# Hybrid decoder layer on one core: the first loads are regrouped over two queues, and the page numbers and index pages are loaded later

### What does this kernel compute?

```python
q, k, v, iq, ik, iw, p = split_proj(x, w_in)          # one projection, 2048 -> 4168
score = sum_h w[t,h] * relu(iq[t,h] . ik[s])          # the indexer, 8 heads of 64
_, idx = lax.top_k(score, topk)                       # sparse attention over the best keys
phys = page_table[idx // PAGE_SIZE]                   # sample keys lie in pages of 128
a = sparse_attend(q, cache_k[phys], cache_v[phys])
m = pooled_means(p) @ w_pool * pool_scale
x = layer_norm(ALPHA * x + concat(a, m) @ w_out)
x = layer_norm(ALPHA * x + conv_ffn(x, w_up, w_down))
```

### What was edited?

Four edits, all in the first 30 us of the program:

- The two halves of chunk 0 are issued from ScalarE's queue, ahead of its first activation, and no longer from SyncE's.
- Chunk 2 and its two blocks of `x` are loaded, rounded and used in halves, as chunks 0 and 1 are. The halves take the semaphores `half_in` a second time, so SyncE waits for the first use of each before it issues.
- Between chunks 0 and 1 TensorE runs 2 fillers in place of 6.
- The page numbers are loaded behind all of this on SyncE's queue, and GpSimd's loop over the index pages waits for `x_high` 8 in place of 2.

```diff
             sp.dma_start(x_raw[:, 0, :], xT[:, 0:T]).then_inc(half_in[0], 16)
-            sp.dma_start(raw[:, 0, 0:CW], w_iq[:, 0, 0:CW]).then_inc(half_in[1], 16)
             sp.dma_start(x_raw[:, 1, :], xT[:, T:2 * T]).then_inc(x_in[0], 16)
-            sp.dma_start(raw[:, 0, CW:2 * CW], w_iq[:, 0, CW:2 * CW]).then_inc(raw_in[0], 16)
-            sp.dma_start(pt_sb[:], pages).then_inc(pages_in, 16)
...
-            load_x(2)
-            load_chunk(2)
+            sp.wait_ge(half_in[0], 16)
+            sp.dma_start(x_raw[:, 4, :], xT[:, 4 * T:5 * T]).then_inc(half_in[0], 16)
+            sp.wait_ge(half_in[1], 16)
+            sp.dma_start(raw[:, 2, 0:CW], w_iq[:, 2, 0:CW]).then_inc(half_in[1], 16)
+            sp.dma_start(x_raw[:, 5, :], xT[:, 5 * T:6 * T]).then_inc(x_in[2], 16)
+            sp.dma_start(raw[:, 2, CW:2 * CW], w_iq[:, 2, CW:2 * CW]).then_inc(raw_in[2], 16)
             load_x(3)
+            sp.dma_start(pt_sb[:], pages).then_inc(pages_in, 16)
...
             chunk_by_block(0, SL_IQ, 0, 0, x_late, NQ, first_blocks)
-            keep_busy(6)
+            keep_busy(2)
             chunk_by_block(1, SL_IQ, 2, 0, x_late, NQ, first_blocks)
-            for c in range(2, 8):
+            chunk_by_block(2, SL_IQ, 4, 0, x_late, NQ, first_blocks)
+            for c in range(3, 8):
...
             pool.wait_ge(pages_in, 16)
-            pool.wait_ge(x_high, 2)
+            pool.wait_ge(x_high, 8)
...
+            act.dma_start(raw[:, 0, 0:CW], w_iq[:, 0, 0:CW]).then_inc(half_in[1], 16)
+            act.dma_start(raw[:, 0, CW:2 * CW], w_iq[:, 0, CW:2 * CW]).then_inc(raw_in[0], 16)
             act.wait_ge(half_in[0], 16)
...
-            for c in range(2, 8):
+            act.wait_ge(half_in[0], 32)
+            act.activation(x_hi[:, 4], x_raw[:, 4], ACT.Copy).then_inc(half_x_hi, 1)
+            act.wait_ge(lo_done, 2)
+            act.dma_start(raw[:, 1, :], weight_chunk(RING + 1)).then_inc(raw_in[1], 16)
+            act.wait_ge(half_in[1], 32)
+            act.activation(w_hi[:, 2, 0:CW], raw[:, 2, 0:CW], ACT.Copy).then_inc(half_w_hi, 1)
+            act.wait_ge(x_in[2], 16)
+            act.activation(x_hi[:, 5], x_raw[:, 5], ACT.Copy).then_inc(x_high, 1)
+            act.wait_ge(raw_in[2], 16)
+            act.activation(w_hi[:, 2, CW:2 * CW], raw[:, 2, CW:2 * CW], ACT.Copy).then_inc(hi_done, 1)
+            for c in range(3, 8):
```

More of the change, by code:

```diff
@@ L1648, in _ @@
                               ALU.subtract).then_inc(lo_done, 1)
-            for c in range(2, 8):
+            dve.wait_ge(half_x_hi, 3)
+            dve.tensor_tensor(x_lo[:, 4], x_raw[:, 4], x_hi[:, 4].bitcast(f32), ALU.subtract).then_inc(half_x_lo, 1)
+            dve.wait_ge(half_w_hi, 3)
+            dve.tensor_tensor(w_lo[:, 2, 0:CW], raw[:, 2, 0:CW], w_hi[:, 2, 0:CW].bitcast(f32),
+                              ALU.subtract).then_inc(half_w_lo, 1)
+            dve.wait_ge(x_high, 3)
+            dve.tensor_tensor(x_lo[:, 5], x_raw[:, 5], x_hi[:, 5].bitcast(f32), ALU.subtract).then_inc(x_low, 1)
+            dve.wait_ge(hi_done, 3)
+            dve.tensor_tensor(w_lo[:, 2, CW:2 * CW], raw[:, 2, CW:2 * CW], w_hi[:, 2, CW:2 * CW].bitcast(f32),
+                              ALU.subtract).then_inc(lo_done, 1)
+            for c in range(3, 8):
                 x_rest(c)
```

### What does the profiler show before the change?

How to read it: one execution, slowest core, us unless ns; L and a number is a source line. 1 busy time by engine, 2 the same in 40 slices (tenths; PEclk the granted TensorE clock), 3 DMA queues, 4 the chain that set the end, 5 groups by cost and what they waited for, 6 DMA issues and landing times.

```text
span 1317.1 us, 25374 instructions
## 1 busy us (share of the span) xinstructions
PE 1294.1 (98%) x9676; PEld 1207.0 (92%) x9676; DVE 788.5 (60%) x1305; ACT 600.9 (46%) x981; POOL 189.5 (14%) x303
## 2 busy tenths in 40 slices
PE   9999999999999999999999999999999999999995
PEld 9988777776669999999999999999999999999995
DVE  5658877774437798765565566556556545443434
ACT  4443322343334566654554565455456333333434
POOL 4510000013210030110010001001000500120202
PEclk9999999999999999999999999999999999999998
DMA  8768999989977455565555555555555655555552
GB/s 273 240 205 305 309 375 364 274 286 363 362 279 254 141 158 163 158 172 166 166 156 175 163 158 173 165 166 154 175 164 156 201 162 162 171 162 163 165 169 72
DMA packets 99276, 271.50 MB, mean 206 GB/s; under 512 B 13161, under 2 KB 21682, under 8 KB 99026
## 3 DMA queue, kind: packets, MB, share of 16 engines
q1 hardware_dynamic: 83266, 221.86, 54.5%
q10 hardware_dynamic: 8464, 28.88, 6.5%
q0 software_dynamic: 7424, 19.15, 4.2%
HBM read 264.66 MB, written 5.18 MB: 205 GB/s over the span
## 4 chain that ended last, share of the span: by engine, by line
PE 91%; DMA 4%; DVE 2%; SPq 1%; issue 1%; ACT 1%; ACTq 0%; DVEq 0%
PE G L506 27%; PE G L507 27%; PE G L508 27%; PE A L865 2%; DMA k_ring<-in_kT_cache 2%; DMA raw<-in_w_iq 1%; PE A L680 1%; PE A L780 1%; SPq L332 1%; PE A L696 0%; DVE w_lo L1597 0%; DVE z L2013 0%; PE A L793 0%; SPq L311 0%; ACT w_hi L1162 0%
## 5 line engine op out<-in xcount | busy, mean ns | idle before, releaser
L1597 DVE TENSOR_TENSOR w_lo<-raw,w_hi 128x1024 fp32r<-128x1024 f32 (+1 forms) x352 | 433.9, 1233 | 385.4 <-ACT w_hi L1162 384.4
L1162 ACT ACTIVATE w_hi<-raw 128x1024 fp32r<-128x1024 f32 (+1 forms) x352 | 371.6, 1056 | 488.9 <-PE G L508 447.5
L506 PE MATMUL G<-x_hi,w_hi 128*128 128x290 f32 (+1 forms) x1664 | 499.9, 300 | 2.2 <-DVE w_lo L1597 1.1
L507 PE MATMUL G<-x_lo,w_hi 128*128 128x290 f32 (+1 forms) x1664 | 494.4, 297 | 0.0
L508 PE MATMUL G<-x_hi,w_lo 128*128 128x290 f32 (+1 forms) x1664 | 491.3, 295 | 0.0
L506 PEld LDWEIGHTS G<-x_hi,w_hi 128*128 128x128 f32 x1664 | 312.2, 188 | 10.7 <-issue 9.5
L507 PEld LDWEIGHTS G<-x_lo,w_hi 128*128 128x128 f32 x1664 | 313.9, 189 | 0.2
L508 PEld LDWEIGHTS G<-x_hi,w_lo 128*128 128x128 f32 x1664 | 312.0, 188 | 0.0
L506 PE MATMUL G<-h_hi,w_hi 128*128 128x288 f32 x704 | 208.6, 296 | 0.0
L507 PE MATMUL G<-h_lo,w_hi 128*128 128x288 f32 x704 | 207.7, 295 | 0.0
L508 PE MATMUL G<-h_hi,w_lo 128*128 128x288 f32 x704 | 207.0, 294 | 0.0
(11 more groups left out here) (347 smaller groups left out, 1364.6 us busy)
## 6 DMA issues: line engine op xcount, KB each, us to landing
raw<-in_w_up SPq DMA_DIRECT2D x176, 512.0 KB, 3.6
raw<-in_w_down SPq DMA_DIRECT2D x88, 512.0 KB, 3.6
k_ring<-in_kT_cache SPq DMA_DIRECT2D x128, 256.0 KB, 4.9
raw<-in_w_in ACTq DMA_DIRECT2D x48, 512.0 KB, 5.3
raw<-in_w_out SPq DMA_DIRECT2D x32, 512.0 KB, 6.7
v_ring_x<-in_v_cache SPq DMA_DIRECT2D x32, 256.0 KB, 5.5
v_ring_x<-in_v_cache POOLq DMA_DIRECT2D x28, 256.0 KB, 6.1
v_ring_p<-in_v_cache SPq DMA_DIRECT2D x20, 256.0 KB, 5.2
```

The lines of the kernel that those rows point to most:

```text
L506: pe.matmul(out, hi, xh, start=start, stop=False)
L507: pe.matmul(out, hi, xl, start=False, stop=False)
L1162: act.activation(w_hi[:, c, 0:width], raw[:, c, 0:width], ACT.Copy).then_inc(hi_done, 1)
L1597: dve.tensor_tensor(w_lo[:, c, 0:width], raw[:, c, 0:width], w_hi[:, c, 0:width].bitcast(f32), ALU.subtract).then_inc(lo_done, 1)
```

### What were the times without the change?

| | |
|---|---|
| median of 3 runs | 1318.0 us (1317.57 to 1318.89) |
| the profiled execution's own time | 1318.8 us |
| its span in the trace | 1317.1 us |
| TensorE (PE) busy | 1294.1 us, 98% |
| VectorE (DVE), ScalarE (ACT), GpSimd (POOL) busy | 60%, 46%, 14% |
| mean granted TensorE clock | 0.996 |

### What did the forecast say?

TensorE, busy nearly throughout the first 100 us, bounds the kernel, with no cover for its stops. Profiled 1318.8 + 14.7 (late `score_raw(0)`) + 2.1 (clock) = 1335.6, or 1334.8 us for the median; range 1330 to 1338.

### What happened to the run time?

Run time went up by 1.2%.

The changed kernel takes 1334.19 us (median of 6 runs, 1332.34 to 1337.05) against 1318.24 us (6 runs, 1317.57 to 1320.57): a ratio of 1.0118, 95% interval 1.0107 to 1.0129. It is 16 us slower. The profiled execution took 1334.55 us with a span of 1332.9 us; the span of before was 1317.1.

What follows compares the result with a forecast made beforehand.

Steps and rivals of the forecast that it cites:

- `x_high` 8 and GpSimd's start: GpSimd's index loop: `x_high` 8 comes at 24.9 us (26.3 less 1.4 given back by moved pages), first issue at 27.3.
- The loop: GpSimd's index-page issues: pace unchanged at 3.63 us per group of four, 57.3 us to the 64th issue at 84.6.
- The landing: Last pages of `ik_a`: landed 4.1 us after the 64th issue, so `score_raw(0)` starts at 88.7, +14.7 us.
- The slack: Before the change, `ik_a` is complete 0.7 to 2.8 us before TensorE reads it at 74.0.
- TensorE's arrival: TensorE reaches `score_raw(0)` at about 72, 2 us earlier than before, and stands for 17 us.
- The clock: Behind TensorE's wait, `score_raw(0)` and what follows start at 1.2 GHz, costing 2.1 us.
- rival 1: Behind the wait at `score_raw(0)`: clock given back at once, or slower pace covered; 1332.7 us, chance 0.12.
- The later stages: Behind `score_raw(0)`: nothing won back, as key pages start behind the score, and no second wait at `score_raw(2)`; 0 us.
- Rival 4: Key stage: some of the wait is won back there, 2.6 us, giving 1332.2 us; chance 0.05.
- The edits of the opening: Opening: fillers 0.84, gap before chunk 2 0.6, before chunk 7 0.7, weights' queue 0; 2.1 us gained, spent in the wait.
- Rival 2: At `score_raw(0)`: index pages are there in time and the opening's gain of 2.1 us stays; 1315.9 us, chance 0.03.
- Rival 3: GpSimd's loop start: `x_high` 8 comes at its earliest, 21.0; shorter wait, +9.4 us, 1329.5 with the clock; chance 0.05.

### Why was the prediction right?

The forecast was 1334.8 us with 1330 to 1338; measured 1334.19. The mechanism was the one named: GpSimd's late start, its fixed loop, one wait of TensorE, a cold clock behind it. Its sizes were less exact than the time looks. Between the profiles 16.8 us were forecast (14.7 + 2.1) and 15.8 measured: the landing took 2.2 us less, the clock 0.2 more and the later stages 1.0 more. These cancel in part, which is luck. The first term below came out right for another reason than the one given, which is luck too.

- **`x_high` 8 and GpSimd's start.** Forecast 24.9 and 27.3; measured 24.14 + 0.70 = 24.84 and 27.21. The numbers were right and the reason was not. The 1.4 us were put down to DMA time that the moved pages give back; but the late pages alone bring `x_high` 8 from 26.3 to 26.1, and the edits of the opening with the pages early bring it to 24.8. By these profiles nearly all of the 1.5 us comes from the opening, whose edits this term of the sum left out.
- **The loop.** Forecast 57.3 us to the 64th issue, at 84.6; measured 57.3 and 84.5. Its pace is its own: the groups from 75.17 to 78.81 were 3.64 us apart while the DMA engines were 0.18 to 0.33 busy, and before the pace was 3.63 at 0.83.
- **The landing.** Forecast 4.1 us, measured 1.9 to 2.3 for the last four pages and 1.9 for the very last. This is the term that was mis-sized: it was taken from the landing of before, when the weight loads were running, but in the wait the ring is full and they stop. In all four profiles in which TensorE got to `score_raw(0)` over 4 us early the last four pages landed in 1.9 to 2.3 us, in the one with fillers too, where TensorE was busy and only the ring stood; in the eight others they took 2.5 to 4.8. That goes with the halted ring and not with an idle TensorE. It isn't simply an idle DMA: from 82 to 84 the engines were at a busy share of about 1, mostly with a load of 608 KB for the pooling stage, and the page issued at 82.74 still landed in 2.3 us. So why the pages land sooner is argued, not shown. So `score_raw(0)` started at 86.56 and not at 88.7: +12.5 in place of +14.7.
- **The slack.** Read as 0.7 to 2.8 us. In the profile of before the last page landed 4.8 us after its issue at 68.5, so it was 0.7. The loop ended 16.0 later; less 0.7 of slack and 2.9 of faster landing, that leaves 12.4 of the 12.5 us.
- **TensorE's arrival.** Forecast about 72, measured 71.96. The opening's gain of 2.1 us was there, and was lost in the wait in full. That the late pages alone, without the other edits, give the same time shows it from the other side.
- **The clock.** Forecast 2.1 us, measured 2.3. The kernel with late pages alone lost 1.8 behind a stop just as long, so a hit within 0.2 is partly chance. The fillers inside the wait took just that away, so rival 1 (1332.7) falls as a mechanism, though its number lay near. It was the timed fillers and not the clock column at the start that gave the price. The Trainium skill, "TensorE: Matmul & The Clock Gate", section "What's actually happening", has the throttled state as the default, from which activity releases TensorE. This trace agrees: the clock column stood at 0.50 behind the wait and came back to 1.00 under work.
- **The later stages.** Forecast 0. The spans differ by 15.8 us, of which 12.5 + 2.3 = 14.8 are explained, and the key stage indeed begins 14.8 us later (129.0 against 114.2). Of the other 1.0 us, 0.6 is a longer key stage (142.1 against 141.5) and 0.4 lies behind it. Rival 4, a part won back there, did not show in this profile. The two other kernels with pages as late have the two shortest key stages, 139.6 and 139.4; whether late pages shorten it or chance did stays open, at one execution each.
- **The edits of the opening.** The sum of 2.1 us was right and its parts were not all. The first weights on ScalarE's queue were put at 0; the first real matmul started 0.48 us later, as the first block of `x` was rounded at 4.38 and not at 3.16. It wasn't the table load, which was over at 3.1. The weights were issued at 0.88, at once and 0.46 us earlier than before, as the better branch of the forecast had it, and yet `x` came later: the small load now goes out in the same moment as the weights of the other queue. Behind it this is made up again. The fillers' 0.84 us was counted as if it stood alone; without the halves the gap ahead of chunk 2 keeps part of it. The 0.7 us ahead of chunk 7 has no clear owner: the gap is gone with the late pages alone, and with the opening's edits and early pages it is gone in one profile and 1.60 us in another. VectorE wasn't idle more than half of the time, as the prediction says, but busy 37.07 of the first 60 us; its added instruction held nothing up.
- **The other rivals.** Rival 2 (1315.9) is what is left without the late pages, and even that came to 1317.3 at best with the halves in. Rival 3 (`x_high` 8 at 21.0) did not happen.

### What carries over to other kernels?

A load that is moved later is free only up to its slack, and the slack is to be read at the end of the loop that it starts, not at its head: 64 page loads of 0.9 us each had 0.7 us to spare in 74. Past that point each us of delay is a us of time (10.1 against 10.2 us from `x_high` 5 to 8), and a long stop of TensorE costs some more for the clock. Before gaps of half a us in an opening are mended, it should be asked whether anything later waits for something that the opening doesn't control. And a term that comes out right should be tested by itself too: one edit alone showed that `x_high` 8 came early for another reason than the one given.

### What was not expected of the hardware?

- The last four pages of 32 KB landed in 1.9 to 2.3 us in the four profiles in which the ring's loads were halted, and in 2.5 to 4.8 us in the eight with them running. If that is the cause, a wait that stops the other traffic shortens itself.
- A stop of 4.6 us already costs clock. With `x_high` 5, TensorE stood from 71.8 to 76.4. The stretches of that kernel:

```profile
74.00:76.00 2.00, 0.00 (x0) 0.00 (x0) 0.00 (x0) 0.00 (x0) 0.83 (x2) 1.00 0.27 72
76.00:78.00 2.00, 1.61 (x16) 0.26 (x16) 0.00 (x0) 0.00 (x0) 1.55 (x3) 0.50 0.23 66
78.00:80.00 2.00, 2.00 (x17) 1.72 (x10) 0.00 (x0) 1.49 (x3) 0.63 (x2) 0.65 0.59 109
```

The clock was at full speed until the stop was nearly over and at 1.2 GHz when the work came; it was back before 80, and 1.4 us were lost. After 14.6 us of standing the loss was 2.3 us, and 1.8 (6.22 - 4.41, from 87.81 to 94.03) in the kernel with late pages alone.

- A small load was usable later when a larger one was issued at the same moment on another queue: 152 KB of `x`, issued at 0.88 in both kernels, was rounded at 3.16 with the weights (256 KB) behind it on the same queue and at 4.38 with them beside it on ScalarE's. It was 3.12 to 3.19 in the four further kernels with the weights on SyncE, and 4.18 to 4.40 in the others with them on ScalarE.
